# Complex rotation of the S5 scan: both parts of a sum in one operation, the sine kept with both signs

## What was changed

The sine is stored twice, plain and negated (a new ScalarE operation per tile). The sine products read real and imaginary part in exchanged order, so that the sum and the difference of a rotation become one operation on both parts (512 elements instead of twice 256). The next tile's sine and the angle sum behind it move from the end of an iteration to a place between the scans and the second rotation.

```diff
-        W = X[:, 0:1024].rearrange("p (s i t) -> p s i t", s=2, i=2)
-        pr = X[:, 1024:2048].rearrange("p (j t) -> p j t", j=4)
-        gin = X[:, 2048:2560].rearrange("p (i t) -> p i t", i=2)
+        W = X[:, 0:1536].rearrange("p (s i t) -> p s i t", s=2, i=3)
+        pr = X[:, 1536:2560].rearrange("p (j t) -> p j t", j=4)
+        sine_negated = signal("sine_negated")
...
-                    cos, sin = (W[:, t % 2, i, :].unsqueeze(1).to_broadcast([P, 2, TP]) for i in range(2))
+                    cos = W[:, t % 2, 0, :].unsqueeze(1).to_broadcast([P, 2, TP])
+                    both_sines = W[:, t % 2, 1:3, :]
+                    other = lambda x: x[:, ::-1]
...
                     tt(by_cos, bu[:, :, 0:TP], cos, ALU.mult)
-                    stt(by_sin, bu[:, :, 0:TP], 2.0, sin, ALU.mult, ALU.mult)
+                    dve.wait_ge(sine_negated.sem, sine_negated.at(t + 1))
+                    stt(by_sin, other(bu[:, :, 0:TP]), 2.0, both_sines, ALU.mult, ALU.mult)
                     tt(hb[:, t % HB, :, TP:T], carried[:, :, :, t], bu[:, :, TP:T], ALU.add).then_inc(
                         bu_taken.sem, bu_taken.up())
                     dve.wait_ge(bu_taken.sem, bu_taken.at(t + 1))
-                    tt(gin[:, 0], by_cos[:, 0], by_sin[:, 1], ALU.add)
-                    st(tt(gin[:, 1], by_cos[:, 1], by_sin[:, 0], ALU.subtract))
+                    st(tt(by_cos, by_cos, by_sin, ALU.add))
...
-                    v.tensor_tensor_scan(gsc[:, 0], mag, gin[:, 0], 0.0, ALU.mult, ALU.add)
-                    st(v.tensor_tensor_scan(gsc[:, 1], mag, gin[:, 1], 0.0, ALU.mult, ALU.add))
-
-                    tt(by_cos, gsc, cos, ALU.mult)
-                    stt(by_sin, gsc, 2.0, sin, ALU.mult, ALU.mult).then_inc(rot_used.sem, rot_used.up())
-                    dve.wait_ge(rot_used.sem, rot_used.at(t + 1))
-                    tt(hr[:, 0:TP], by_cos[:, 0], by_sin[:, 1], ALU.subtract)
-                    tt(hi[:, 0:TP], by_cos[:, 1], by_sin[:, 0], ALU.add).then_inc(state_ready.sem, state_ready.up())
+                    v.tensor_tensor_scan(gsc[:, 0], mag, by_cos[:, 0], 0.0, ALU.mult, ALU.add)
+                    st(v.tensor_tensor_scan(gsc[:, 1], mag, by_cos[:, 1], 0.0, ALU.mult, ALU.add))
+
                     if t + 1 < NT:
                         sine(t + 1)
+                    tt(by_cos, gsc, cos, ALU.mult)
+                    stt(by_sin, other(gsc), 2.0, both_sines, ALU.mult, ALU.mult).then_inc(rot_used.sem, rot_used.up())
+                    dve.wait_ge(rot_used.sem, rot_used.at(t + 1))
+                    tt(hb[:, t % HB, :, 0:TP], by_cos, by_sin, ALU.subtract).then_inc(state_ready.sem, state_ready.up())
...
-                for t in range(2):
-                    half_angles(t)
-                    cosine(t)
+                def negate(t):
+                    act.wait_ge(rot_ready.sem, rot_ready.at(t + 1))
+                    nc.scalar.activation(W[:, t % 2, 2, :], W[:, t % 2, 1, :], ACT.Copy, scale=-1.0).then_inc(
+                        sine_negated.sem, sine_negated.up())
+
+                half_angles(0)
+                cosine(0)
+                negate(0)
+                half_angles(1)
+                cosine(1)
                 for p in range(NT // 2):
...
                             t = 2 * p + c
+                            if t + 1 < NT:
+                                negate(t + 1)
                             if t + 2 < NT:
                                 half_angles(t + 2)
                                 copy_states(t)
```

More of the change, by code:

```diff
@@ L1065, in _ @@
                     bu = ps[:, 3 + 2 * (t % 2):5 + 2 * (t % 2), :]
-                    cos, sin = (W[:, t % 2, i, :].unsqueeze(1).to_broadcast([P, 2, TP]) for i in range(2))
+                    cos = W[:, t % 2, 0, :].unsqueeze(1).to_broadcast([P, 2, TP])
+                    both_sines = W[:, t % 2, 1:3, :]
+                    other = lambda x: x[:, ::-1]
                     sc = lambda j: s5p[:, j, t:t + 1]
-                    hr, hi = hb[:, t % HB, 0, :], hb[:, t % HB, 1, :]
                     dve.wait_ge(cos_ready.sem, cos_ready.at(2 * t + 2))
@@ L1662, in build @@
                        bu_taken, state_ready, state_copied, y_done, y_taken, angle_ready,
-                       half_ready, cos_ready))
+                       half_ready, cos_ready, sine_negated))
         Q = H[:, 0:KB * T].rearrange("p (k t) -> p k t", t=T)
```

## What the kernel has to compute

```python
bu_re = jnp.einsum('blgc,gnc->blgn', uf, bb_re)
bu_im = jnp.einsum('blgc,gnc->blgn', uf, bb_im)
a_re = jnp.broadcast_to(ab_re, bu_re.shape)
a_im = jnp.broadcast_to(ab_im, bu_re.shape)
pw_re, pw_im, h_re, h_im = lax.associative_scan(
    cplx_affine_combine, (a_re, a_im, bu_re, bu_im), axis=1)
...
y = jnp.einsum('gcn,blgn->blgc', c_re, h_re) - jnp.einsum('gcn,blgn->blgc', c_im, h_im)
...
k = (mn @ p['xa_wk']).reshape(bsz, MEM_LEN, XA_HEADS, XA_HEADDIM)
v = (mn @ p['xa_wv']).reshape(bsz, MEM_LEN, XA_HEADS, XA_HEADDIM)
```

## Baseline

| | us |
|---|---|
| median of 3 runs | 1572.99 |
| profiled execution, its own time | 1573.09 |
| its span in the trace | 1570.1 |
| TensorE busy | 1484.5 (95%) |
| VectorE busy | 688.7 (44%) |
| ScalarE busy | 381.7 (24%) |

### Profiler output for the unedited kernel

The page is one execution under the profiler, slowest core; times in us unless marked ns, Lnnn a source line. Parts: engine busy times, 40 slices in busy tenths (PEclk is TensorE's granted clock), DMA queues, the critical chain, the costliest instruction groups (busy, mean ns, idle before and its releaser), DMA issues. The chain is left out here.

```text
span 1570.1 us, 20682 instructions
## 1 busy us (share of the span) xinstructions
PE 1484.5 (95%) x8088; PEld 1042.3 (66%) x8096; DVE 688.7 (44%) x1831; ACT 381.7 (24%) x1008; POOL 78.4 (5%) x129
## 2 busy tenths in 40 slices
PE   7999998999989799999999699969999999999996
PEld 4888886777778678888886387754544454445433
DVE  3546418999956760000445101131433333333436
ACT  3010103444432431111112111132222222222214
POOL 1110100000000020010000000010000000000001
PEclk9999999999999999999999799979999999999998
DMA  9744454344342757444657946318999999999991
GB/s 263 241 148 142 126 173 132 121 146 157 121 156 97 232 168 267 160 137 131 214 215 256 365 136 243 133 55 362 412 402 399 408 408 395 407 408 407 394 423 75
DMA packets 204847, 378.31 MB, mean 241 GB/s; under 512 B 25315, under 2 KB 159759, under 8 KB 179778
## 3 DMA queue, kind: packets, MB, share of 16 engines
q1 hardware_dynamic: 200090, 372.75, 65.3%
q10 hardware_dynamic: 4664, 4.28, 0.8%
HBM read 364.49 MB, written 11.54 MB: 239 GB/s over the span
## 5 line engine op out<-in xcount | busy, mean ns | idle before, releaser
L934 PE MATMUL ps<-ring,M 128*128 128x256 f32 x1024 | 231.7, 384 | 0.0
L2463 PE MATMUL ps<-ring,M 128*64 128x512 f32 x1024 | 223.3, 594 | 0.4 <-ACT M L2624 0.4
L934 PEld LDWEIGHTS ps<-ring,M 128*128 128x128 f32 x1024 | 192.8, 191 | 34.0 <-issue 8.8
L642 PE MATMUL ps<-X,ring 128*128 128x264 f32 x896 | 204.7, 390 | 0.0
L642 PEld LDWEIGHTS ps<-X,ring 128*128 128x128 f32 x896 | 170.5, 192 | 29.4 <-issue 0.4
L2463 PEld LDWEIGHTS ps<-ring,M 128*64 128x64 f32 x1024 | 72.1, 137 | 137.8 <-issue 137.0
L1875 PE MATMUL ps<-X,ring 128*128 128x264 f32 x512 | 117.7, 386 | 1.6 <-PEq L1245 1.6
L2316 PE MATMUL ps<-X,ring 128*128 128x264 f32 x512 | 118.5, 391 | 0.0
L320 PE MATMUL ps<-SH,ring 128*128 128x264 f32 x512 | 114.2, 386 | 1.3 <-ACT M L947 1.3
L2521 PE MATMUL ps<-SH,M 128*64 128x512 f32 x512 | 113.4, 595 | 1.3 <-DVE XT L2901 1.3
L2316 PEld LDWEIGHTS ps<-X,ring 128*128 128x128 f32 x512 | 97.1, 192 | 19.2 <-issue 1.7
(11 more groups left out here) (493 smaller groups left out, 1606.8 us busy)
## 6 DMA issues: line engine op xcount, KB each, us to landing
SH<-in_moe_w_down SPq DMA_DIRECT2D x32, 2048.0 KB, 12.4
ring<-in_moe_w_gate SPq DMA_DIRECT2D x64, 1024.0 KB, 12.3
ring<-in_moe_w_up SPq DMA_DIRECT2D x64, 1024.0 KB, 14.2
ring<-in_w_in SPq DMA_DIRECT2D x14, 2048.0 KB, 8.3
ring<-in_xa_wk SPq DMA_DIRECT2D x8, 2048.0 KB, 9.1
ring<-in_xa_wv SPq DMA_DIRECT2D x8, 2048.0 KB, 9.0
ring<-in_w_out SPq DMA_DIRECT2D x8, 2048.0 KB, 8.6
ring<-in_xa_wq SPq DMA_DIRECT2D x8, 2048.0 KB, 8.2
```

The lines of the kernel that those rows point to most:

```text
L642: mm = nc.tensor.matmul(ps[:, n % 4, 0:T], w[:, d, o * P:(o + 1) * P], xn[:, d, :], start=(d == 0), stop=(d == KB - 1))
L934: mm = nc.tensor.matmul(ps[:, kv_bank(s), a * 256:(a + 1) * 256], memT[:, k, a * P:(a + 1) * P], w[:, k, :], start=(k == 0), stop=(k == KB ...
L2463: mm = nc.tensor.matmul(ps[64 * e:64 * e + 64, 0, :], xg[:, p % 3, k, e, :], gate_up_unit(e, half)[:, :, k % 8, :], start=(k == 0), stop=( ...
```

## A guess before measuring

TensorE's own order was taken to set the rotation stage's end, with 4.5 us lost waiting for ScalarE. An earlier copy (1.0 us) and VectorE's gain (0.7 us), about 1.6 us together, gave 1571.4 us, range 1568.0 to 1574.8.

## Timing with the edit

Run time stayed within half a per cent, up by 0.2%.

With the change the kernel took 1576.65 us (median of 20 runs, 1574.16 to 1578.63); before, run beside it, 1573.4 us (20 runs). The ratio is 1.002, 95% interval 1.0014 to 1.0026: slower by 0.2%, or 3.2 us.

The account below looks back on a forecast made before the run.

Parts of the forecast that it names:

- What bounds the stage: Rotation stage, about 243 to 458 us: TensorE's own order sets the end; it loses 4.5 us waiting for ScalarE's scaled copy.
- 0.10 us more when the next one must wait for its result: VectorE, 512-wide operation: 0.61 us of the queue plus this wait, against 0.68 us for two 256-wide ones.
- a gain of 0.03 to 0.04 us an iteration: VectorE's two sums: first from 0.78 to 0.71 us, second from 0.68 to 0.71 us, without a sine to hide the wait.
- The merged sums: VectorE's 512-wide sums replacing pairs of 256-wide ones: a small gain, some 0.7 us by the last waiting transpose.
- The copy on ScalarE 1.0 us earlier: ScalarE's queue at an iteration's end: half angles run during the second rotation, leaving about 1.2 us instead of 2.2 us; counts once.
- the whole forecast sum: Rotation stage: 1.0 us from ScalarE's earlier copy and 0.7 us from VectorE, about 1.6 us faster.
- 0.7 for VectorE's pace: VectorE's iterations: 0.03 to 0.04 us saved in each, some 0.7 us by the last waiting transpose.
- strongest way to the other side: VectorE: late negated sine or its wait costs 0.15 us an iteration, ending at 1576.1 us; slower by over 0.2%: chance 0.16.
- nothing later would give back or take more: After the rotation stage: the gain of about 1.6 us carries to the end, as nothing later depends on another clock.

## Looking back

### Why the prediction was wrong

The forecast was 1571.4 us, 1.6 us faster than before, with a range up to 1574.8 us; the change measured 1576.65 us against 1573.4 us, 3.2 us slower. The main cause of the loss is the moved sine, not the merged operations: VectorE's sine used to follow the operation that writes an iteration's state and to cover the waits that open the next iteration. Uncovered, they made the spacing from the state operation to the next product 0.99 us in most iterations, and an iteration 6.44 us instead of 6.18 us. With the wait for the last state alone moved onto the product, so that the other waits are worked off ahead of it, the spacing was 0.73 us, an iteration 6.17 us and the time 1571.89 us (0.9988 of before, interval 0.9979 to 0.9998).

- What bounds the stage: right. TensorE sets the end by its own order and loses time only where it waits for the others. After the change two of its waits, for ScalarE's scaled copies (4.5 to 6.3 us) and for VectorE's release of the inputs (3.2 to 4.3 us), grew by 2.9 us together, and the stage by 3.05 us. Before, the stage's last inputs started 1.46 us after the VectorE operation that frees their buffer, without a wait; now they follow it by 0.22 us, after a wait of 0.36 us, so from there on the slower VectorE sets the end.
- "0.10 us more when the next one must wait for its result", taken for both merged sums (the first ends the turning of the input, the second writes the state), and from it a gain of 0.03 to 0.04 us an iteration: the step that failed. It held for the first sum, which takes 0.73 us with its wait in the trace after (254.86 to 255.59 us; forecast 0.71 us). It was mis-sized for the second: there the next operation is the first of an iteration, with three waits beside the one for the state in iterations 1 to 5 and five from iteration 6 on, where two more wait instructions follow the one for the state. The extra over 0.61 us was 0.21 us in the early iterations and 0.38 us later. The forecast saw that no sine would hide this wait any longer, but it priced one wait and left out those behind it. Most iterations lost 0.26 us where they should have gained 0.03 us; over the stage VectorE became 4.1 us slower. That it is the lost cover and not the merging is shown by the kernel before with the sine moved early and nothing merged: 0.71 us for a 0.34 us operation and 1581.33 us, 7.6 us slower than before.
- The merged sums: their gain was larger than forecast where the cover stays. With the sine put back at the end and all else of the change kept, the sum that writes the state took 0.61 us of the queue instead of 0.68 us, an iteration took 6.05 us (0.13 us less) and the kernel 1571.47 us, 2.3 us faster than before (0.9986, interval 0.9976 to 0.9995).
- The copy on ScalarE 1.0 us earlier relative to an iteration's end: the mechanism was right. Half angles ran during the second rotation, and in the iteration at about 330 to 337 us the copy began 1.3 us after the iteration's last operation had left the queue (336.09 to 337.36 us) instead of 2.2 us (333.95 to 336.19 us). The slower VectorE took it back: tied to its pace, the copy came 93.6 us after the stage's first S5 inputs where it had come after 93.0 us. With the state wait alone moved onto the product the whole forecast sum came out: 1.9 us faster measured, 1.6 us forecast (its terms, 1.0 for the copy and 0.7 for VectorE's pace, add up to 1.7 us). In its trace the last transposes that wait for ScalarE start 1.80 us earlier in the stage, 0.97 us of it because the copy follows the iteration's end sooner and 0.83 us because the iteration ends earlier. That the second part comes near the forecast 0.7 us is partly luck: most iterations gained only 0.01 us, and the rest came from every fourth one, with the added S5 output (6.45 instead of 6.58 us).
- The forecast's strongest way to the other side, a late negated sine, named a wait that costs VectorE 0.15 us an iteration and ended at 1576.1 us. The path was the right one: a slower VectorE first uses up TensorE's slack and then shows in its waits. The wait was another. The one for the negated sine cost nothing: the two first products stay 0.61 us apart (342.92 to 343.53 us), and ScalarE had the negation done in time.
- That nothing later would give back or take more: borne out. In the changed kernel and its three variants stage and whole kernel moved together, within 0.4 us of each other.

The trace's own explanation would have misled. It puts 5.4 us of VectorE's idle time down to ScalarE's state copies, 18 times 0.30 us. With only VectorE's wait for its own state moved, the copies follow the state as they did (0.73 us behind its start, before that edit 0.72 us) and the idle time is gone.

### What to carry to other kernels

Independent work between a result and the waits that need it pays for those waits; before moving it, look at what the next instruction waits for, how many waits there are, and which of them comes last in time. A wait that is satisfied late should be the last one worked off, best on the operation itself, with the long satisfied ones ahead of it. Idle time that the trace gives to another engine, always of the same length and just after an own result, is worth a look at the queue's own waits first.

### What the runs showed of the hardware

Waits that are already satisfied have a price when they stand behind one that is not. In the spacing from the state operation to the next product, which is 0.61 us with no wait for it: 0.72 us with the wait on the product itself, 0.82 us with it on the last wait instruction in front, and 0.99 us with two more wait instructions behind it. From these spacings the estimate is 0.10 us for a wait on an instruction of its own and, halved, 0.085 us for each further one. Each of the two further instructions carries two waits here, and no run separates the price of the instruction from that of its waits. A 256-wide operation shows the same extras with the sine early and nothing merged: 0.34 us with no wait for it, 0.55 us and 0.72 us with the second and the third of these orders. Covered by 0.67 us of other work, the same waits cost nothing that the trace shows: with the sine back at the end the spacing is 1.28 us, 0.61 us and that work.

The Trainium skill's page "Perfetto Trace Analysis", section "Identifying Dependency Chains", says that an instruction waiting on several engines may have wait instructions put in front of it; this program has three in front of the product, which agrees. The spacing of 0.99 us shows in addition that they can cost time. Its page "VectorE: DVE Perf Modes", section "The DRAIN you can't avoid", reports that eight copies took as long with a semaphore after each as with one after the last, and concludes that the semaphore costs nothing extra there. Here 512-wide operations start 0.72 us apart with a wait for the one before and 0.60 us apart without, so for a wait on the result the measurement differs.

The exchanged order of parts in the operands of the sine products cost nothing that shows: line 1081 has a mean of 681 ns in the trace after the change, its predecessor 678 ns before.
